# A decode layer on one core: the prompt's attention steps placed among the page turns of the cached attention

## What was changed

Only steps 0 to 2 of the attention stay among the gate units. The calls for steps 3 to 34 (the last three only finish earlier steps) go among the page turns, four for each of the eight samples. The sample bodies of TensorE, ScalarE and VectorE are written out for samples 1 to 7, where a hardware loop stood. Attention scores use PSUM bank 6 alone (before: 4 and 5), turned probabilities bank 7, attention output a quarter of bank 3 that VectorE copies out after every second step; group scores use bank 2 alone and turned groups bank 4 alone (before: two banks each). Half of the ring of key pages lies in two of the four buffers of raw weights, so that only units 0 and 1 of the output projection are requested ahead of the pages, and units 2 and 3 behind the last page turn. The split of unit 1, and the split of the prompt's attention output into high and low parts, come behind the sample loop.

```diff
         b_out_rows = scr[0:2 + DEC_B * 2, 0, 0:B_WIDTH]
-        k_page, _ = ab("k_pages", [P, KR, A_WIDTH], at=at_h + 12 * T * 4 - KR * A_WIDTH * 4)
+        k_page_kept, _ = ab("k_pages", [P, KR // 2, A_WIDTH], at=at_h + 12 * T * 4 - KR // 2 * A_WIDTH * 4)
         v_page, _ = ab("v_pages", [P, PAGES, A_WIDTH], at=at_h + 12 * T * 4)
-        k_turned, _ = ab("k_turned", [P, 2, NP, GP * PAGE], at=at_over)
-        s_rows, _ = ab("s_rows", [P, 2, GP * PAGE], at=at_over + 16384)
-        s_dec, _ = ab("s_decode", [P, PAGES, NS], at=at_over + 20480)
+        k_turned = [ab("k_turned", [P, NP, GP * PAGE], at=at_hd + x * KD * T * 4)[0] for x in range(2)]
         p_dec, _ = ab("p_decode", [P, PAGES, NS], at=at_over + 22528)
...
+        out_first = gemms["ab_out"]["first"]
+        k_page_raw = [place("k_pages_raw", [P, KR // 4, A_WIDTH], F32, at=at_w + (out_first + 2 + x) % RAW * KU * P * 4)[0]
+                      for x in range(2)]
+        w_free = at_w + (RAW + (out_first + 1) % 2) * KU * P * 4
+        s_rows, _ = place("s_rows", [P, 2, GP * PAGE], F32, at=w_free)
+        s_dec, _ = place("s_decode", [P, PAGES, NS], F32, at=w_free + 2 * KU * P * 4)
...
         STEPS = 2 * NP * PT
-        slot_of = lambda t: 10 + 5 * t // 2
-        step_in = {slot_of(t): t for t in range(STEPS + 3)}
-        assert max(step_in) < 96
+        step_in = {64: 0, 74: 1, 84: 2}
+        later_step = lambda b, x: 3 + 4 * b + x
+        assert later_step(DEC_B - 1, 3) == STEPS + 2
...
         def turned_out(op, b, g):
 
             x, G = g % 2, g // GP
-            to = k_turned[:, G % 2, :, (g % GP) * PAGE:(g % GP + 1) * PAGE]
+            to = k_turned[G % 2][:, :, (g % GP) * PAGE:(g % GP + 1) * PAGE]
             op(to, ps[:, x, :].rearrange("p (q n) -> p q n", n=PAGE)).then_inc(sem(f"k_turned{x}"), 1)
...
-            sp_gemm(e, gemms["ab_out"], only=[0])
+            sp_unit(e, gemms["ab_out"], 0, 0)
+            sp_unit(e, gemms["ab_out"], 0, 1)
...
                 since(e, "k_page_turned", b * PAGES + (g - KR + 1))
-                e.dma_start(k_page[:, KR - 1 - g % KR, :].rearrange("p (o n) -> p o n", o=1),
+                e.dma_start(key_page(g).rearrange("p (o n) -> p o n", o=1),
...
                 load_key_page(0, g)
-            e.wait_ge(sem("scores_ready"), STEPS)
+            e.wait_ge(sem("w_lo_ready"), out_first)
             for g in range(KR // 2, KR):
                 load_key_page(0, g)
...
             load_pages(DEC_B - 1, False)
+            e.wait_ge(sem("k_page_turned"), DEC_B * PAGES)
+            sp_unit(e, gemms["ab_out"], 0, 2)
+            sp_unit(e, gemms["ab_out"], 0, 3)
             sp_gemm(e, gemms["ab_out"], only=[1])
...
                     e.wait_ge(sem("aug_ready"), i + 1)
-                since(e, "probs_ready", t - 1)
+                since(e, "probs_ready", t)
                 n = (c + 1) * P
-                out = ps[:, 4 + t % 2, 0:n]
...
                 for k in range(c + 1):
-                    mm = e.transpose(ps[:, 6, k * P:(k + 1) * P], probs[:, t % 2, k * P:(k + 1) * P], ident[:, :])
+                    mm = e.transpose(ps[:, 7, k * P:(k + 1) * P], probs[:, t % 2, k * P:(k + 1) * P], ident[:, :])
                 mm.then_inc(sem("probs_turned_psum"), 1)
 
             def pv(t):
                 i, a, c = step(t)
                 e.wait_ge(sem("probs_turned"), t + 1)
-                if t % 8 == 0:
-                    since(e, "o_taken", i)
+                if a == 0:
+                    since(e, "o_taken", t // 2)
                 for k in range(c + 1):
-                    mm = e.matmul(ps[64 * a:64 * a + 64, 7, c * P:(c + 1) * P], v_rows[:, i, k, 64 * a:64 * a + 64],
+                    mm = e.matmul(ps[64 * a:64 * a + 64, 3, 3 * P:4 * P], v_rows[:, i, k, 64 * a:64 * a + 64],
                                   probs_t[:, t % 2, k * P:(k + 1) * P], start=k == 0, stop=k == c)
                 mm.then_inc(sem("pv_done"), 1)
...
-                since(e, "s_rows_ready", b * 4 + (G - 1))
+                since(e, "s_rows_ready", b * 4 + G)
                 for q in range(NP):
-                    mm = e.matmul(ps[q * NS:(q + 1) * NS, 2 + 4 * (G % 2), :], q_now[:, q * 40:q * 40 + NS],
-                                  k_turned[:, G % 2, q, :], start=True, stop=True)
+                    mm = e.matmul(ps[q * NS:(q + 1) * NS, 2, :], q_now[:, q * 40:q * 40 + NS],
+                                  k_turned[G % 2][:, q, :], start=True, stop=True)
                 mm.then_inc(sem("group_scored"), 1)
 
             def group_turn(b, G):
                 e.wait_ge(sem("s_rows_ready"), b * 4 + (G + 1))
 
-                since(e, "group_out", b * 4 + (G - 1))
-                if G == 1:
+                since(e, "group_out", b * 4 + G)
+                if G == 0:
                     since(e, "shifted", b)
                 for x in range(GP):
-                    mm = e.transpose(ps[:, turn_bank(G), x * P:(x + 1) * P], s_rows[:, G % 2, x * PAGE:(x + 1) * PAGE],
+                    mm = e.transpose(ps[:, 4, x * P:(x + 1) * P], s_rows[:, G % 2, x * PAGE:(x + 1) * PAGE],
                                      ident[:, :])
                 mm.then_inc(sem("group_turned"), 1)
...
 
             e.wait_ge(sem("gpsimd_stage"), nth["ab_zeros"])
             e.wait_ge(sem("proj_ready"), 23)
-            for g in range(4):
-                page_turn(0, g)
+            page_turn(0, 0)
+            page_turn(0, 1)
             e.wait_ge(sem("proj_ready"), 24)
+            attention(later_step(0, 0))
+            page_turn(0, 2)
+            page_turn(0, 3)
             group_scores(0, 0)
+            attention(later_step(0, 1))
+            e.wait_ge(sem("conv_b_ext"), MB)
+            for m in range(MB):
+                mm = e.transpose(ps[0:2 + 2 * DEC_B, 5, m * P:(m + 1) * P], b_tail[:, m, :], ident[:, :])
+            mm.then_inc(sem("tensor_stage"), reached("b_tail_psum"))
+            attention(later_step(0, 2))
             for g in range(4, 8):
                 page_turn(0, g)
             group_scores(0, 1)
             new_scores(0)
-            e.wait_ge(sem("o_taken"), NP)
             group_turn(0, 0)
             for g in range(8, 12):
                 page_turn(0, g)
+            e.wait_ge(sem("new_out"), 1)
+            attention(later_step(0, 3))
             group_scores(0, 2)
             group_turn(0, 1)
             for g in range(12, 16):
                 page_turn(0, g)
             group_scores(0, 3)
             group_turn(0, 2)
-            e.wait_ge(sem("conv_b_ext"), MB)
-            for m in range(MB):
-                mm = e.transpose(ps[0:2 + 2 * DEC_B, 5, m * P:(m + 1) * P], b_tail[:, m, :], ident[:, :])
-            mm.then_inc(sem("tensor_stage"), reached("b_tail_psum"))
             group_turn(0, 3)
             e.wait_ge(sem("scalar_stage"), nth["b_tail_out"])
...
-            with e.Fori(1, DEC_B) as b:
-                for g in range(3):
-                    page_turn(b, g)
+            for b in range(1, DEC_B):
+                page_turn(b, 0)
+                page_turn(b, 1)
+                e.wait_ge(sem("o_decode_ready"), PRIMED + b - 1)
+                attention(later_step(b, 0))
+                page_turn(b, 2)
                 maxima_turned(b - 1)
                 page_turn(b, 3)
                 maxima_spread(b - 1)
                 page_turn(b, 4)
                 group_scores(b, 0)
-                for g in range(5, 8):
-                    page_turn(b, g)
-                new_scores(b)
+                page_turn(b, 5)
+                attention(later_step(b, 1))
+                page_turn(b, 6)
+                page_turn(b, 7)
                 page_turn(b, 8)
                 group_scores(b, 1)
+                e.wait_ge(sem("o_taken"), 2 * b + 1)
+                new_scores(b)
                 group_turn(b, 0)
                 value_pages(b - 1, range(8))
-                for g in range(9, 13):
-                    page_turn(b, g)
+                page_turn(b, 9)
+                page_turn(b, 10)
+                e.wait_ge(sem("new_out"), b + 1)
+                attention(later_step(b, 2))
+                page_turn(b, 11)
+                page_turn(b, 12)
                 group_scores(b, 2)
                 group_turn(b, 1)
                 value_pages(b - 1, range(8, PAGES))
                 new_values(b - 1)
-                for g in range(13, 16):
-                    page_turn(b, g)
+                page_turn(b, 13)
+                page_turn(b, 14)
+                e.wait_ge(sem("inv_ready"), b)
+                attention(later_step(b, 3))
+                page_turn(b, 15)
                 group_turn(b, 2)
                 group_scores(b, 3)
+                e.wait_ge(sem("o_taken"), 2 * b + 2)
                 turn_output(b - 1)
                 group_turn(b, 3)
...
-            def o_out(i):
-                e.wait_ge(sem("pv_done"), 8 * i + 8)
-                e.copy(proj[:, i, 0:SEQ], ps[:, 7, :]).then_inc(sem("o_taken"), 1)
```

(170 more changed lines are left out.)

7 lines of the change are left out of this document (3 added, 4 removed).

## The program it belongs to

```python
def mixer_ab(h, w_in, b_f, conv_w, w_out, past_kvf, conv_buf):
    proj = h @ w_in                  # q, k, v, f_pre | gate_b, gate_c, u
    ...
    logf = jax.nn.log_sigmoid(f_pre.astype(jnp.float32) + b_f.astype(jnp.float32))
    ...                              # with a cache: pages gathered by page_table ahead of k, v, logf
    o_a = fox_attention(q, k_all, v_all, logf_all, q_offset).reshape(bsz, length, A_WIDTH)
    y_conv, new_buf = causal_depthwise_conv(gate_c * u, conv_buf, conv_w)
    o_b = gate_b * y_conv
    out = jnp.concatenate([o_a, o_b.astype(o_a.dtype)], axis=-1) @ w_out

def fox_attention(q, k, v, logf, q_offset):
    ...
        s = jnp.einsum('bqhd,bkhd->bhqk', q_blk, k).astype(jnp.float32) * scale
        s = s + c_q[..., :, None] - c_k[..., None, :]
        s = jnp.where(key_pos[None, :] <= q_pos[:, None], s, -jnp.inf)
        p = jax.nn.softmax(s, axis=-1).astype(v.dtype)
        return jnp.einsum('bhqk,bkhd->bqhd', p, v)
```

## Where the time went without the edit

| | before |
|---|---|
| median of 3 runs (lowest, highest) | 2719.87 us (2717.62, 2722.52) |
| the profiled execution's own time | 2721.09 us |
| its span in the profile | 2719.2 us |
| TensorE matmul busy | 2624.5 us (97%) |
| VectorE / ScalarE / GpSimd busy | 1252.3 / 873.1 / 429.5 us |
| mean granted TensorE clock | 0.987 |
| chain that ended last, by engine | PE 90%, DVE 5%, issue 1%, ACT 1% |
| key pages, value pages | 128 transfers of 256 KB each |

### One profiled run, no edit

How to read it: one execution, slowest core, us unless ns; L and a number is a source line. 1 busy time by engine, 2 the same in 40 slices (tenths; PEclk the granted TensorE clock), 3 DMA queues, 4 the chain that set the end, 5 groups by cost and what they waited for, 6 DMA issues and landing times.

```text
span 2719.2 us, 51772 instructions
## 1 busy us (share of the span) xinstructions
PE 2624.5 (97%) x20485; PEld 2462.9 (91%) x20485; DVE 1252.3 (46%) x2012; ACT 873.1 (32%) x1531; POOL 429.5 (16%) x617
## 2 busy tenths in 40 slices
PE   7999999999888999999999999999999989999998
PEld 6999999977544899999999999989989979999998
DVE  6444325555544254442264442267646565444423
ACT  2222224133433242222242222243344444322221
POOL 3000003000343010000020000055335542000001
PEclk9999999999999899999999999999999989999998
DMA  3322322321899222233223233223310123323331
GB/s 114 90 85 85 106 80 71 79 72 58 286 340 327 74 77 85 85 99 92 74 70 91 87 94 97 74 60 85 85 37 1 32 71 109 93 85 92 98 88 42
DMA packets 397752, 262.99 MB, mean 97 GB/s; under 512 B 10984, under 2 KB 370613, under 8 KB 397608
## 3 DMA queue, kind: packets, MB, share of 16 engines
q1 hardware_dynamic: 386096, 223.03, 27.9%
q0 software_dynamic: 11536, 38.28, 4.2%
HBM read 251.71 MB, written 9.56 MB: 96 GB/s over the span
## 4 chain that ended last, share of the span: by engine, by line
PE 90%; DVE 5%; issue 1%; ACT 1%; POOL 1%; DMA 1%; SPq 0%; DVEq 0%; POOLq 0%; ACTq 0%
PE ps L496 68%; PE ps L482 5%; PE ps L2320 2%; PE ps L1433 1%; PE ps L2336 1%; PE ps L1445 1%; PE ps L1485 1%; PE ps L510 1%; PE ps L1376 1%; PE ps L1394 1%; PE ps L539 1%; PE ps L1377 1%; POOL xT L1027 1%; PE ps L2344 1%; DVE hd_lo L1001 1%
## 5 line engine op out<-in xcount | busy, mean ns | idle before, releaser
L474 DVE TENSOR_TENSOR w_lo<-w_raw,w_hi 128x1024 fp32r<-128x1024 f32 (+1 forms) x314 | 422.9, 1347 | 961.7 <-ACT w_hi L467 960.1
L496 PE MATMUL ps<-hd_hi,w_hi 128*128 128x272 f32 x3712 | 774.7, 290 | 4.5 <-DVE w_lo L474 4.3
L496 PE MATMUL ps<-hd_lo,w_hi 128*128 128x272 f32 x3712 | 767.7, 288 | 0.0
L496 PE MATMUL ps<-hd_hi,w_lo 128*128 128x272 f32 x3712 | 763.9, 287 | 0.0
L467 ACT CAST w_hi<-w_raw 128x1024 fp32r<-128x1024 f32 (+1 forms) x314 | 350.9, 1118 | 1104.6 <-PE ps L496 1029.9
L496 PEld LDWEIGHTS ps<-hd_hi,w_hi 128*128 128x128 f32 x3712 | 581.0, 189 | 13.4 <-issue 13.0
L496 PEld LDWEIGHTS ps<-hd_lo,w_hi 128*128 128x128 f32 x3712 | 584.5, 189 | 0.0
L496 PEld LDWEIGHTS ps<-hd_hi,w_lo 128*128 128x128 f32 x3712 | 582.0, 189 | 0.0
L1027 POOL TENSOR_TENSOR xT<-xT,rstd_rows 128x272 f32<-128x272 f32 x96 | 84.5, 909 | 1687.4 <-DVE rstd_rows L1052 1687.4
L496 PE MATMUL ps<-h_hi,w_hi 128*128 128x272 f32 x1232 | 255.3, 289 | 0.0
L496 PE MATMUL ps<-h_lo,w_hi 128*128 128x272 f32 x1232 | 254.6, 288 | 0.0
(11 more groups left out here) (522 smaller groups left out, 3078.7 us busy)
## 6 DMA issues: line engine op xcount, KB each, us to landing
w_raw<-in_ffn_w_gate_dram SPq DMA_DIRECT2D x88, 512.0 KB, 3.7
w_raw<-in_ffn_w_up_dram SPq DMA_DIRECT2D x88, 512.0 KB, 3.7
w_raw<-in_ffn_w_down_dram SPq DMA_DIRECT2D x64, 704.0 KB, 4.5
k_pages<-in_cache_a_k_dram SPq DMA_DIRECT2D x128, 256.0 KB, 4.5
v_pages<-in_cache_a_v_dram POOLq DMA_DIRECT2D x128, 256.0 KB, 4.6
w_raw<-in_c_w_in_dram SPq DMA_DIRECT2D x33, 512.0 KB, 4.0
w_raw<-in_ab_w_in_dram SPq DMA_DIRECT2D x25, 512.0 KB, 3.9
w_raw<-in_ab_w_out_dram SPq DMA_DIRECT2D x8, 512.0 KB, 3.5
```

The lines of the kernel that those rows point to most:

```text
L474: e.tensor_tensor(w_lo[:, n % 2, 0:nk * P], raw[:, n % RAW, 0:nk * P], w_hi[:, n % 2, 0:nk * P].bitcast(F32), ALU.subtract).then_inc(sem(" ...
L496: mm = e.matmul(ps[:, bank + h, 0:TH], w, x[:, k0 + k, half(h)], start=first and k == 0 and w is wh and x is x_hi, stop=last and k == nk - ...
```

## Forecast, written ahead of the run

TensorE was taken to bound the gate stretch and, nearly, the pages, where transfers run at 94 to 98% as well. 78 us saved less 60 us returned made about 18 us faster: 2702 us, range 2678 to 2724.

## Timing with the edit

The edit hardly moved the run time (-0.39%).

| | before | after |
|---|---|---|
| median of 7 runs (lowest, highest) | 2718.18 us (2714.16, 2722.52) | 2709.03 us (2699.59, 2713.92) |
| ratio to before, 95% interval | | 0.9961 (0.9947 to 0.9975) |
| the profiled execution's time, its span | 2721.09, 2719.2 us | 2705.91, 2704.2 us |
| last weight matmul of the gate units | 685.4 us | 606.1 us |
| first value page of sample 0 | 719.72 us | 654.28 us |

The account below looks back on a forecast made before the run.

Parts of the forecast that it names:

- Moving 29 steps takes 78 us out of the gate units: Gate units: moving 29 of the 32 attention steps away saves an estimated 78 us; the three that stay are short.
- The price of 2.75 us a step: Gate stretch, 560 to 684 us: attention takes 71.6 us for steps 6 to 31, or 2.75 us a step.
- The pages give back 60 us: Page samples: the moved attention returns 60 us over eight samples with their lighter ends, 7.5 to 8 us a sample.
- Four steps were priced at 11 us a sample: Each page sample: four attention steps bring 11 us at the price of the gate stretch.
- 2 us for waits that they would fill: Each page sample: the attention steps fill about 2 us of TensorE's waits, mostly for copies of turned pages.
- 1 us for issue time of the hardware loop: Each page sample: the written-out bodies give back about 1 us of issue time.
- The single banks and the extra copies do not bind: Page samples: single banks and extra copies on ScalarE and VectorE do not bind, both being busy under half a sample.
- Behind the last sample, 2 us more were set against 3 us less: After the last sample: output split and late weight units add about 2 us; some 3 us of value-page waiting falls away.
- forecast below 80%: Page samples: the pages then need less than 80% of the transfer rate and stop mattering.
- The way to the slower side that the prediction named: Page samples: TensorE meets work queued behind page copies, 35 us a sample, 24 us more, 2726 us; slower by over 0.2%: 0.14.
- 32 forecast: Page samples: a sample with four attention steps takes some 32 us, up from 24.5 us.

## Looking back

### Why the prediction was right in its direction, and which terms missed

The attention went from one stage in which TensorE is always busy (124.00 of 124 us from 560 to 684 us) into another in which it is busy for 128.98 of 147.55 us (six samples), so most of its cost moved with it. That is the main cause: with every attention step taken out of the kernel before, 79.4 us are gone; with the 29 later steps taken out of the pages of the changed kernel, 57.6 us are gone. The three steps that did not move are 2.5 of the 79.4 us. So the moved work cost 76.9 us at the old place and 57.6 at the new one, a gain of 19.3 us; the new arrangement (other order, single PSUM banks, moved key ring, late weight units) took 8.7 us of it, which leaves the measured 10.6 us (ratio 0.9961, interval 0.9947 to 0.9975). The 79.4 and 57.6 us are good to some 5 and 6 us either way.

- "Moving 29 steps takes 78 us out of the gate units": right. The last weight matmul of these units came at 606.1 instead of 685.4 us, 79.3 us earlier. The price of 2.75 us a step behind it was a little high (76.9 by 29 is 2.65), since the 71.6 us counted for steps 6 to 31 also hold the values of three steps before them.
- "The pages give back 60 us": the attention alone gave back 57.6 us. But 60 was all that the prediction had for the pages, and with the arrangement the profiled executions return 13.9 us up to the first value page and 50.6 us in six samples, 64.5 us. Of its parts two missed and offset each other, which is luck. Four steps were priced at 11 us a sample, less 2 us for waits that they would fill and 1 us for issue time of the hardware loop. The loop written out alone made a sample 24.35 instead of 24.50 us long and the kernel no faster (ratio 1.0, 0.9988 to 1.0013). Against the changed kernel without its later steps, TensorE's idle time over six samples fell from 19.7 to 11.5 us, 1.4 us a sample, and its busy time rose from 127.4 to 186.6 us, 9.9 us a sample. So the sample became 8.5 us longer by 9.9 - 1.4, where 7.5 to 8 was forecast by 11 - 2 - 1.
- Where the 19.3 us come from can be read from the same two traces. Over all page stretches, TensorE's idle time fell by 14.6 us (3.1 ahead of the first value page, 8.1 in six samples, 3.4 behind them): that much attention ran where TensorE had stood idle. The other 5 us are TensorE's own time: the steps kept it busy for 74.4 us there, against 79.3 us at the old place. The chain of waits of the kernel before shows a part that fits. In the gate units:

```profile
676.10 2.45 PE ps L496 x18
678.55 0.44 PE ps L1385 x4
678.98 0.80 PE ps L1394 x6
679.78 1.71 PE ps L496 x12
```

and in the output projection, where nothing interrupts:

```profile
904.52 30.07 PE ps L496 x240
```

240 weight matmuls in 30.07 us are 0.1253 us each. At that rate 18 take 2.26 us and 12 take 1.50 us, but they took 2.45 and 1.71: each interruption costs the weights 0.2 us, which the 2.75 us a step contained. For the 32 moved calls that is an estimated 6 us.
- "The single banks and the extra copies do not bind": right in a steady sample. Without the later steps the new arrangement runs a sample in 24.5 us, as before; with them in, no run tells the banks apart.
- A term for the start of the pages was missing. From the end of the gate units to the first value page the changed kernel takes 48.2 us where it took 34.3, and six of the moved calls lie there. Without the later steps the new arrangement takes 37.8 us, against 31.6 us in the kernel before without any attention. Of these 6.2 us, 3.9 are more idle time of TensorE and 2.3 are more busy time, at a granted clock of 0.91 instead of 1.00. Putting the end of the convolution back to its old place did not recover them: with that alone the stretch took 54.3 us and the kernel stood at ratio 0.9978. Which pieces of the new order cost them stays open.
- Behind the last sample, 2 us more were set against 3 us less: this step failed. The stretch from the last sample's values to the unbroken run of weights became 1.7 us longer, and TensorE's wait for the last value pages fell only from 2.5 to 1.6 us. First before, then after (waited for, us in total, times, longest):

```profile
PE ps L1485 <- DMA v_pages<-in_cache_a_v_dram: 2.5, 1, 2.5
PE ps L1498 <- DMA v_pages<-in_cache_a_v_dram: 1.6, 1, 1.6
```

The chain of waits of the changed kernel, at its end:

```profile
873.71 0.52 issue
874.23 5.80 DMA v_pages<-in_cache_a_v_dram
880.08 1.06 PE ps L1498 x8
```

and the last transfer of the kernel before:

```profile
889.00 3.19 DMA v_pages<-in_cache_a_v_dram
```

The last request leaves GpSimd at 874.23 us, since a value page is asked for only once the page of the sample before is used, and requests follow each other every 1.16 us; the lower transfer rate in the samples ahead (78% busy, as forecast below 80%) did not shorten that chain. It lands 5.80 us later, where it took 3.19 us before, and beside it run transfers that the change itself put there: units of the output projection that are now requested behind the last page turn. The DMA queues from that request to its landing (packets, MB, share of the 16 engines), after (q0 the value pages, q1 the weights) and then before, where the weights' queue moved nothing:

```profile
q0 software_dynamic: 375, 1.21, 57.3%
q1 hardware_dynamic: 1288, 0.65, 39.2%
```

```profile
q0 software_dynamic: 189, 0.58, 59.2%
```

Without any later steps it is the same: the last page takes 5.43 us in the new arrangement and 3.13 us in the old one, and TensorE waits for value pages for 3.9 and 2.4 us. That is 1.5 of the 1.9 us by which the arrangement lengthens this stretch. No run moved the late units alone. The Trainium skill, "DMA: Bandwidth & Descriptors", section "Anatomy of one DMA — SWDGE (gpsimd) path", gives 2.0 us plus the bytes by 436 thousand per us, an estimate of 2.6 us for these 256 KB; this case's transfers took 3.19 us and, beside the weights, 5.80 us, and the measurement decides.
- The way to the slower side that the prediction named, TensorE meeting work of VectorE that stands ahead in the queue, is real, but cost less than the 3 us a sample given for it: the samples take 33.0 us on average, against 32 forecast and 35 feared. It shows in the samples in which VectorE writes the decay rows of the next heads at the sample's head: TensorE waits 1.6 us there, and in the profile one of them had the granted clock at 0.50 of full speed from 780 to 785 us and took 37.51 us. With these four writes moved behind the normalisation, TensorE waits 1.2 us at another place, the sample takes 34.33 us and the clock stays at 1.00. Of two kernels that differ in this alone and ran on one chip, the one with the writes moved stands at ratio 0.9947 to the kernel before and the other at 0.9978.

### What to carry to other kernels

Work moved off one stage is gained mainly as far as the new stage has idle time of the same engine (14.6 of 19.3 us here): subtract the engine's busy time from the stage, not the other units' slack. Price the move by taking the work out at both places, 79.4 us (32 steps) and 57.6 us (29 steps) here, and add the start of the new stage as a term of its own, 6.2 us here. A wait that a tail shows should be followed back to what asked for the transfer, and forward to what the change puts beside it, before it is booked as saved.

### What the runs showed of the hardware

Waits of nearly the same length had different ends. In the changed kernel TensorE was busy for 3.40 of 5 us from 775 to 780 us, its longest wait 1.6 us, at a clock of 0.89, and then ran at 0.50, the lower of its two levels (1.2 GHz), for 5 us; that sample took 37.51 us. Another sample of the same kernel had the same wait of 1.6 us, kept the clock at 1.00 and took 34.51 us. With VectorE's writes of the decay rows moved behind the normalisation, TensorE waited 1.2 us in one piece a little further on, the clock stayed at the upper level, and the sample took 34.33 us. The Trainium skill, "TensorE: Matmul & The Clock Gate", Part 1, has the clock set by how busy TensorE has been lately. The trace agrees in that the fall stood behind a stretch in which TensorE was busy for 3.40 of 5 us; why one wait was followed by it and the other was not, no run here shows.

With the end of the convolution late in both kernels, moving those four writes, which changes such a sample by 0.2 us at full clock (34.51 to 34.33 us), took 8.4 us from the kernel by the ratios, and the mean granted clock over all executions went from 0.986 or 0.987 to 0.989 to 0.991.

A value page of 256 KB landed 3.19 us after its request where the weights' queue moved nothing, and 5.80 us after it where that queue took 39% of the DMA engines beside it.
